# Retention heads moved from behind attention into the input projection of a two-block transformer kernel

## The chip, the cores and the metric

The program runs on one core of a Trainium2 chip. The time is the device time of one execution in microseconds (us), the median of several runs. A core has five engines with instruction queues of their own: TensorE (PE, matrix products; its weight loads are listed as PEld), VectorE (DVE), ScalarE (ACT), GpSimd (POOL) and SyncE (SP, which here only issues DMA transfers). They synchronise through semaphores. Products of PE land in eight PSUM banks.

## The reference

One transformer block with two mixers, followed by a second, larger block. The change lies in the first block only. Cut to that:

```python
xn = rms_norm(h, ln1_w)
proj = xn @ w_in                       # q, k, v of attention, gate, and rq, rk, rv, rg of retention
o_nsa = nsa_mixer(q, kc, vc, ks, vs, kw, vw, gate, ...)   # compressed + selected + windowed attention
o_ret = retention_mixer(rq, rk, rv, rg, ret_norm_w)
mix = concat([o_nsa, o_ret], -1)
h = h + mix @ w_out
h = h + relu(rms_norm(h, ln2_w) @ w_up) ** 2 @ w_down     # first block; the second follows

# retention, per head (4 heads, 64 wide in q and k, 128 wide in v), written without its chunks
w = (rope(rq) @ rope(rk).T) * decay    # decay[i, j] = gamma ** (i - j) * 64 ** -0.5 for i >= j, else 0
y = w @ rv
y = (y - mean(y)) * rsqrt(var(y) + eps) * ret_norm_w
o_ret = silu(rg) * y
```

The sequence has 512 tokens, the model is 1024 wide, all in float32.

## The kernel before

**Weights.** All large weight matrices come as one stream of tiles of 128 x 2048 elements (1 MB), 16 blocks of 128 columns each. SP loads a tile into one of two buffers `raw`; ACT writes its rounded part into `whi` (line 924, `hi_upto`); POOL writes the rest into `wlo` in four quarters (line 1437). PE does three products for each block (lines 442 to 444, or 485 to 487 where tokens are the rows of the result). ACT may overwrite `whi` only when PE has finished the tile two before, SP may overwrite `raw` only when POOL has finished the tile two before. ACT asks for a split in its own program order, between its other work.

**Input projection.** The list `WIN` names 23 chunks of 8 blocks (24 products each) and their order: compressed, plain and windowed keys and values, queries, gates, then rq, rk, rg, rv of retention. In each step `c` of the loop PE computes chunk `c`, then small products for the chunks before it (`post1`: sums of squares or transposes; `post2`: the rotation for rope, line 573) and, from c = 11 on, the compressed branch: `hidden` (line 582), `compressed_keys` (597), `compressed_values` (607), `compressed_scores` (618), `compressed_turn` (466). ACT takes every chunk out of its bank, DVE does the rope and the softmax of the compressed branch (`cmp_scores`, `cmp_probs`). Small products use the four banks of pool "T" in turn, the chunks the two of pool "G", outputs the two of pool "O": a product whose bank is still being read waits for it.

**Attention.** 128 units (4 token tiles x 8 heads x 2 branches) run through PE scores (663), DVE mask and maximum (1665), ACT exp (1107), DVE normalisation (1679), PE transposes (466), ACT copies (1118) and PE values (690), software-pipelined by hand. `mixed` (1689, 1691) splits the result of each token tile into `Bhi` and `Blo`; the last one stands behind all units.

**Retention.** Behind attention, each head: PE `rs` (line 714, four products of widths 512 to 128), DVE times `decay` into `RW` (1713), PE `ry` (725, ten products), DVE group norm (1721 to 1731) with a square root on ACT between (1127), DVE `YN` (1736), PE transposes `mixT` (466), DVE times gate and weight (1746), and the split into `Bhi`, `Blo` (1537, 1539). Two heads overlap. `decay` (1 MB) is loaded by SP once the last chunk is full.

**Behind it.** `mix_done` lets SP reload the residual `X` (2 MB, line 2400) and then go on with the weight tiles: tile 12 is loaded and split before attention, tile 13 and those after it are not. The output projection `wout` uses tiles 12 to 15, 48 products each.

## Time and profile before

| what | us |
|---|---|
| median of 3 runs | 1625.22 |
| fastest and slowest run | 1622.55, 1626.01 |
| profiled execution, span | 1627.1 |
| PE busy | 1502.4 (92%) |
| DVE busy | 893.7 (55%) |
| POOL busy | 645.8 (40%) |
| ACT busy | 583.0 (36%) |

The span runs from the first to the last instruction of the one execution that was profiled; it lies 1.9 us above the median of the timed runs. A timeline lists an engine's instructions in order of time, merged where equal ones follow each other; the bracket at a row's end says how long the engine had been idle before and which instruction let it go on. A float32 product shows as two instructions, so "x8" in line 714 is one head's four products. The granted PE clock is 1.00 at 2.4 GHz and 0.50 at 1.2 GHz. The busy time of an engine is an average over stages that have different limits, so the stretches are looked at one by one.

### The profile page before, as it was taken

The page shows a single profiled execution, that of the slowest core. Times are in us where ns is not written, and L with a number is a line of the kernel's source. Part 1 is how long each engine was busy: PE and PEld are TensorE (multiplying, and loading weights), DVE is VectorE, ACT ScalarE, POOL GpSimd, SP SyncE. Part 2 cuts the span into 40 slices and gives each one's busy share as a digit, 9 for nine tenths or more (in the row PEclk, how much of TensorE's full clock was granted, in tenths as well). Part 3 has the DMA queues.
Part 4 walks back from the last instruction along what each step waited for, and adds up shares of the span by engine and source line. Part 5 has one row for each costly group of instructions (what it writes and reads, how often), then busy time and mean ns, then how long its engine had stood idle before and what let it go on. Part 6 is the DMA issues. An engine that isn't in the chain of part 4 may idle for free. (4 is left out here: it accounts for less than half of the span.)

```text
span 1627.1 us, 19483 instructions
## 1 busy us (share of the span) xinstructions
PE 1502.4 (92%) x7136; PEld 1208.0 (74%) x7136; DVE 893.7 (55%) x1509; ACT 583.0 (36%) x858; POOL 645.8 (40%) x456
## 2 busy tenths in 40 slices
PE   5999988788989999997999899989996999999996
PEld 4776855667878878886878677768885888888885
DVE  4762378626977778477646245534647433332337
ACT  5332377116212121224334466353416332331231
POOL 2432300033644555563544223244542345445542
PEclk9999989899999999998899899899997999999998
DMA  7322000042654646220463533225322322333231
GB/s 292 105 78 72 30 24 2 1 168 100 209 202 155 220 152 235 79 95 31 160 133 111 155 136 136 91 81 189 139 78 78 104 92 90 104 104 104 78 104 52
DMA packets 48181, 185.70 MB, mean 114 GB/s; under 512 B 12960, under 2 KB 14112, under 8 KB 33248
## 3 DMA queue, kind: packets, MB, share of 16 engines
q1 hardware_dynamic: 30240, 165.53, 29.1%
q10 hardware_dynamic: 17856, 19.01, 4.2%
q8 instruction: 57, 0.93, 0.2%
q14 instruction: 28, 0.23, 0.0%
HBM read 169.71 MB, written 12.58 MB: 112 GB/s over the span
## 5 line engine op out<-in xcount | busy, mean ns | idle before, releaser
L1437 POOL TENSOR_TENSOR wlo<-raw,whi 128x512 fp32r<-128x512 f32 x448 | 640.2, 1460 | 948.8 <-ACT whi L924 948.6
L442 PE MATMUL bank<-Ahi,whi 128*128 128x512 f32 x1088 | 438.4, 403 | 13.6 <-DVE X L1506 6.8
L443 PE MATMUL bank<-Alo,whi 128*128 128x512 f32 x1088 | 429.2, 395 | 0.0
L444 PE MATMUL bank<-Ahi,wlo 128*128 128x512 f32 x1088 | 428.8, 394 | 0.0
L924 ACT ACTIVATE whi<-raw 128x2048 fp32r<-128x2048 f32 x113 | 216.8, 1918 | 270.3 <-PE bank L487 210.1
L442 PEld LDWEIGHTS bank<-Ahi,whi 128*128 128x128 f32 x1088 | 208.0, 191 | 62.4 <-issue 7.7
L443 PEld LDWEIGHTS bank<-Alo,whi 128*128 128x128 f32 x1088 | 208.2, 191 | 44.8 <-issue 2.4
L444 PEld LDWEIGHTS bank<-Ahi,wlo 128*128 128x128 f32 x1088 | 207.7, 191 | 44.3
L485 PE MATMUL bank<-whi,Bhi 128*128 128x512 f32 x496 | 195.3, 394 | 5.8 <-POOL wlo L1437 5.7
L486 PE MATMUL bank<-wlo,Bhi 128*128 128x512 f32 x496 | 194.5, 392 | 0.0
L487 PE MATMUL bank<-whi,Blo 128*128 128x512 f32 x496 | 194.5, 392 | 0.0
L485 PEld LDWEIGHTS bank<-whi,Bhi 128*128 128x128 f32 x496 | 94.2, 190 | 27.3 <-POOL wlo L1437 7.7
L487 PEld LDWEIGHTS bank<-whi,Blo 128*128 128x128 f32 x496 | 94.0, 189 | 19.6
L486 PEld LDWEIGHTS bank<-wlo,Bhi 128*128 128x128 f32 x496 | 94.0, 190 | 19.4
L2322 DVE TENSOR_SCALAR FG<-GP,par 128x512 f32<-128x512 f32 x22 | 12.0, 546 | 142.6 <-ACT GP L1418 142.6
L1781 DVE CUSTOM_DVE_ANT_0 junk<-adaw,cB 128x1024 f32<-128x1024 f32 x48 | 76.3, 1590 | 22.9 <-DMA adaw<-in_ada 17.6
L466 PE MATMUL bank<-con,N 128*128 128x128 f32 x128 | 25.4, 363 | 45.1 <-ACT N L943 22.7
L1145 ACT ACTIVATE G<-bank 128x512 f32<-128x512 f32 x32 | 19.1, 598 | 130.9 <-PE bank L444 130.9
L1990 DVE TENSOR_TENSOR G<-G 128x512 f32<-128x512 f32 x32 | 33.0, 1031 | 55.9 <-ACT G L1145 55.6
L466 PEld LDWEIGHTS bank<-con,N 128*128 128x128 f32 x128 | 20.8, 189 | 49.4 <-ACT N L945 24.2
L1317 ACT ACTIVATE stage<-bank,par 128x512 f32<-128x512 f32 x32 | 21.9, 683 | 87.1 <-PE bank L444 63.5
L1510 DVE TENSOR_TENSOR G<-bank,G2b 128x512 f32<-128x512 f32 x24 | 16.6, 692 | 63.3 <-PE bank L487 62.8
(380 smaller groups left out, 1929.4 us busy)
## 6 DMA issues: line engine op xcount, KB each, us to landing
raw<-in_ws SPq DMA_DIRECT2D x113, 1024.0 KB, 5.0
adaw<-in_ada SPq DMA_DIRECT2D x48, 512.0 KB, 4.7
spill<-stage ACTq DMA_DIRECT2D x32, 256.0 KB, 2.1
X<-in_x SPq DMA_DIRECT2D x8, 512.0 KB, 6.6
gates<-spill SPq DMA_DIRECT2D x16, 256.0 KB, 5.5
w1k<-in_w1k SPq DMA_DIRECT2D x1, 2048.0 KB, 16.5
w1v<-in_w1v SPq DMA_DIRECT2D x1, 2048.0 KB, 20.8
XM<-spill ACTq DMA_DIRECT2D x8, 256.0 KB, 4.4
```

Source lines behind the costliest of these rows:

```text
L442: pe.matmul(ps[:], wh, hi[:, k], start=(k == 0), stop=False)
L443: pe.matmul(ps[:], wh, lo[:, k], start=False, stop=False)
L444: ins = pe.matmul(ps[:], wl, hi[:, k], start=False, stop=(k == kn - 1))
L466: ins = pe.transpose(ps[0:cols, i * width:i * width + rows], s, ident[0:rows, 0:rows])
L485: pe.matmul(ps[:], h, wh, start=(k == 0), stop=False)
L486: pe.matmul(ps[:], h, wl, start=False, stop=False)
L487: return pe.matmul(ps[:], l, wh, start=False, stop=stop)
L924: act.activation(whi[n % 2][:], raw[n % RAW][:], ACT.Copy).then_inc(sem("hi_split"), 1)
L1317: act.activation(stage[k % 3][:], ps[:], ACT.Sigmoid if kind == "om" else ACT.Identity, bias=p_(f"b_{kind}", n)).then_inc(taken(name)[0], 1)
L1437: pool.tensor_tensor(wlo[slot][:, part], raw[slot][:, part], rd(whi[slot][:, part]), ALU.subtract).then_inc(sem("lo_split"), 1)
L1781: dve.tensor_tensor_reduce(junk[:], adaw[t % 3][:], cB[:], 1.0, 0.0, ALU.mult, ALU.add, mod[:, t:t + 1]).then_inc(sem("ada_used"), 1)
L1990: tt(r[:], r[:], r[:], ALU.mult).then_inc(sem("dve_step"), 1)
```

## The change

`WIN` is put in a new order: after the gate come rq0, rk0, rv0, rq1, rk1, rv1, rg0, rv2, rg1, rv3, rg2, rg3. `RET_AT = [15, 17, 19, 21]` gives the step at which each head starts. From c = 15 on PE computes the first half of a chunk (blocks 0 to 3), then a piece of retention, then the second half. Scores of head h come at step b, values at b + 1, the transposes at b + 3; the last head's transposes come inside attention. ACT takes one square root at each step b + 1. DVE multiplies with decay at b, does the group norm at b + 1 and the gate at b + 3, in place in `RG`; the four splits into `Bhi`, `Blo` alone stay behind attention. The compressed branch is shifted too: one `compressed_scores` in each of the steps 17 to 20 in place of two in 17 and 18, `hidden_rows` of DVE one step earlier and so on. ACT splits tile 13 ahead of attention, SP loads it earlier, reloads `X` once rope and the last transposes of rv are done, and goes on with tiles 14 and 15. `decay` is loaded right behind the masks. Buffers of attention move to the room of `Ahi` and `Alo`.

```diff
+RET_AT = [15, 17, 19, 21]
...
+            def retention_step(c):
+                for h, b in enumerate(RET_AT):
+                    if c == b:
+                        retention_scores(h)
+                    elif c == b + 1:
+                        retention_values(h)
+                    elif c == b + 3 and h < RET_H - 1:
+                        retention_turn(h)
...
+                elif c >= RET_AT[0]:
+                    ps, where = bank("G")
+                    blocks_of(ps, n, Ahi, Alo, range(4))
+                    retention_step(c)
+                    done(blocks_of(ps, n, Ahi, Alo, range(4, 8)), n, where)
...
-                elif c in (17, 18):
-                    compressed_scores(2 * c - 34)
-                    compressed_scores(2 * c - 33)
-                elif c in (19, 20):
+                if 17 <= c < 21:
+                    compressed_scores(c - 17)
+                if 19 <= c < 23:
                     compressed_turn(c - 19)
...
+                if u == 2:
+                    retention_turn(RET_H - 1)
...
+                if c - 1 in RET_AT:
+                    act.wait_ge(sem("rvar_ready"), A.due("rvar_ready"))
+                    act.activation(sd[:], sd[:], ACT.Sqrt).then_inc(sem("sd_ready"), 1)
...
+                if 17 <= c < 21:
+                    c_exp(c - 17)
+                if 19 <= c < 23:
+                    c_turned(c - 19)
...
+            hi_upto(last_tile(INDEX["wout.0.1"]))
...
+                if c in RET_AT:
+                    decayed(RET_AT.index(c))
+                if c - 3 in RET_AT[:-1]:
+                    retention_out(RET_AT.index(c - 3))
+                if c - 1 in RET_AT:
+                    group_norm(RET_AT.index(c - 1))
...
-                if c == 16:
+                if c == 15:
                     hidden_rows()
...
+            for h in range(RET_H):
+                split_to(Bhi[:, 4 + h], Blo[:, 4 + h], RG[:, h], "B_ready")
             dve.sem_inc(sem("mix_done"), 1)
...
-            n_win = last_tile(INDEX[WIN[-1]]) + 2
+            n_win = last_tile(INDEX[WIN[-1]]) + 3
...
+            sp.dma_start(decay[:], d["decay"].rearrange("p (a b) -> p a b", a=4)).then_inc(sem("decay_in"), 16)
...
-            sp.wait_ge(sem("mix_done"), L.due("mix_done"))
+            sp.wait_ge(sem("roped"), len(ROPED))
+            sp.wait_ge(*full("turn_rv3"))
```

ACT, from the end of the projection to the first exp of attention. `RG` and `F` take a chunk out of its bank, `RV` and `cT` take transposes out, `whi` is a weight split, `sd` the square root of the group norm, `Pr` the exp. Before:

```order
L924 ACTIVATE whi_51<-raw_49 128x2048 [waits full_G1,raw_in0]
L1051 ACTIVATE F_88<-bank 128x512 [waits full_G0]
L1014 ACTIVATE RV<-bank 128x4x128 [waits full_T3]
L1014 ACTIVATE RV<-bank 128x4x128 [waits full_T1]
L1029 ACTIVATE cT<-bank 128x256 [waits full_T0]
L1029 ACTIVATE cT<-bank 128x256 [waits full_T2]
L1107 ACTIVATE Pr_128,SUM<-sS_122,NM 128x128 [waits free_T3]
```

Now:

```order
L939 ACTIVATE whi_51<-raw_49 128x2048 [waits full_G1,raw_in0]
L1068 ACTIVATE RG<-bank 128x512 [waits full_T2,full_G0]
L1075 ACT_TABLE_LOAD
L1075 ACTIVATE sd<-sd 128x4 [waits rvar_ready]
L1044 ACTIVATE cT<-bank 128x256 [waits full_T1]
L939 ACTIVATE whi_52<-raw_50 128x2048 [waits full_G0,raw_in1]
L1122 ACT_TABLE_LOAD
L1122 ACTIVATE Pr_131,SUM<-sS_125,NM 128x128 [waits free_T2]
```

A square root, the split of tile 13 and two loads of function tables now stand between the last chunk and the first exp; two `RV` copies and one `cT` have moved ahead.

PE, the small products around chunk 21 of the changed kernel (the chunk's own products are left out, "..." stands for each half): `KCM` are compressed scores, `cP` compressed transposes, `RQ` retention scores of head 3, `F` the transposes of rv3.

```order
L616 MATMUL bank<-KCM,Q 128x32 [waits free_T3]
...
L616 MATMUL bank<-KCM,Q 128x32 [waits free_T0]
...
L464 MATMUL bank<-con,cP_115 128x128 [waits free_T1,cp_ready]
...
L633 MATMUL bank<-RQ,RK 128x512 [waits free_T2,roped]
L633 MATMUL bank<-RQ,RK 128x384 [waits free_T3]
L633 MATMUL bank<-RQ,RK 128x256 [waits free_T0]
L633 MATMUL bank<-RQ,RK 128x128 [waits free_T1]
...
L464 MATMUL bank<-con,F_86 128x128 [waits free_T2,free_G0]
```

Before, the scores of a retention head followed each other and the values directly, behind attention:

```order
L690 MATMUL bank<-PT_137,VT 64x128
L714 MATMUL bank<-RQ,RK 128x512 [waits free_T3]
L714 MATMUL bank<-RQ,RK 128x384 [waits free_T0]
L714 MATMUL bank<-RQ,RK 128x256 [waits free_T1]
L714 MATMUL bank<-RQ,RK 128x128 [waits free_T2]
...
L725 MATMUL bank<-RV,RW_140 128x128 [waits free_O0,rw_ready]
```

Each head's four scores now wait for the four "T" banks that the compressed branch filled last.

SP's transfers from the masks on. Before:

```order
L2391 DMA masks<-in_masks 128x1536 [waits full_T2,full_T1]
L2369 DMA raw_50<-in_ws 128x2048 [waits lo_split]
L2369 DMA raw_49<-in_ws 128x2048 [waits lo_split]
L2396 DMA decay<-in_decay 128x2048 [waits full_G0]
L2400 DMA X<-in_x 128x1024 [waits mix_done]
```

Now:

```order
L2402 DMA masks<-in_masks 128x1536 [waits full_T2,full_T1]
L2403 DMA decay<-in_decay 128x2048
L2380 DMA raw_50<-in_ws 128x2048 [waits lo_split]
L2380 DMA raw_49<-in_ws 128x2048 [waits lo_split]
L2380 DMA raw_50<-in_ws 128x2048 [waits lo_split]
L2410 DMA X<-in_x 128x1024 [waits full_T2,roped]
```

`decay` has moved ahead of tile 11, tile 13 ahead of `X`, and `X` no longer waits for the mixers.

## Rows read from the trace of the kernel before

**Rows 1.** busy time by stretch: us, PE, PEld, DVE, ACT, POOL, PE clock, DMA share, GB/s

```profile
147.80:201.50 53.70, 50.73 (x258) 41.34 (x258) 17.55 (x46) 16.08 (x24) 17.65 (x14) 0.94 0.14 50
201.50:291.10 89.60, 80.22 (x661) 49.30 (x659) 68.37 (x230) 67.99 (x198) 2.80 (x3) 0.92 0.04 13
291.10:331.50 40.40, 28.03 (x130) 22.88 (x129) 26.80 (x83) 0.89 (x5) 0.00 (x0) 0.77 0.00 1
331.50:389.50 58.00, 50.69 (x226) 41.08 (x224) 20.71 (x40) 18.91 (x36) 20.11 (x16) 0.96 0.31 118
389.50:1627.10 1237.60, 1165.54 (x5336) 959.37 (x5336) 677.10 (x998) 424.87 (x508) 556.94 (x384) 0.96 0.37 125
```

**Rows 2.** timeline of PE through the retention stage: start us, us, instruction [idle before <-releaser]

```profile
291.11 2.42 PE L714 MATMUL bank<-RQ,RK 64*128 64x512 f32 x8
...
314.11 0.66 PE L466 MATMUL bank<-con,YN 128*128 128x128 f32 x4 [1.38 <-DVEq L1741]
...
314.61 2.40 PE L725 MATMUL bank<-RV,RW 128*128 128x128 f32 x20
...
331.55 0.78 PE L485 MATMUL bank<-whi,Bhi 128*128 128x512 f32 x1
```

**Rows 3.** timeline of PE in the output projection

```profile
336.69 0.39 PE L485 MATMUL bank<-whi,Bhi 128*128 128x512 f32 x1
...
344.65 0.39 PE L487 MATMUL bank<-whi,Blo 128*128 128x512 f32 x1
...
348.31 0.50 PE L485 MATMUL bank<-whi,Bhi 128*128 128x512 f32 x1 [3.27 <-POOL wlo L1437]
```

**Rows 4.** timeline of DVE after attention

```profile
292.05 0.69 DVE L1691 TENSOR_TENSOR Blo<-bank,Bhi 128x512 fp32r<-128x512 f32 x1
...
304.47 1.36 DVE L1736 TENSOR_SCALAR YN<-bank,mv,sd 128x128 f32<-128x128 f32 x4
```

**Rows 5.** timeline of PE at the end of step 16

```profile
157.38 1.10 PE L607 MATMUL bank<-w2v,HVr 128*128 128x64 f32 x8 [2.97 <-DVE HVr L1587]
```

**Rows 6.** windows of two later stretches, columns as in Rows 1

```profile
159.00:162.60 3.60, 3.60 (x10) 2.79 (x10) 0.00 (x0) 0.00 (x0) 0.00 (x0) 0.53 0.00 0
206.80:221.50 14.70, 14.13 (x76) 8.08 (x76) 9.80 (x46) 9.57 (x40) 0.00 (x0) 0.54 0.01 2
```

**Rows 7.** timeline of ACT: table loads, a weight split

```profile
197.33 1.91 ACT L924 ACTIVATE whi<-raw 128x2048 fp32r<-128x2048 f32 x1
...
201.56 0.60 ACT L1051 ACTIVATE F<-bank 128x512 f32<-128x512 f32 x1 [2.32 <-PE bank L444]
...
204.02 0.40 ACT L1107 ACTIVATE Pr<-sS,NM 128x128 f32<-128x128 f32 x1
...
288.99 0.87 ACT L1118 ACTIVATE PT<-bank 128x384 f32<-128x384 f32 x2 [0.69 <-PE bank L466]
289.88 1.28 ACT L1127 ACT_TABLE_LOAD   x1
...
303.94 0.21 ACT L1127 ACTIVATE sd<-sd 128x4 f32<-128x4 f32 x1 [12.78 <-DVE sd L1728]
```

**Rows 8.** timeline of PE where attention begins

```profile
201.14 0.39 PE L444 MATMUL bank<-Ahi,wlo 128*128 128x512 f32 x1
...
206.08 0.71 PE L466 MATMUL bank<-con,Pr 128*128 128x128 f32 x2 [0.78 <-DVE Pr L1679]
```

**Rows 9.** timeline of DVE, one turn of the compressed branch

```profile
184.88 0.42 DVE L1612 TENSOR_REDUCE m<-cP 128x8 f32<-128x256 f32 x1 [3.52 <-ACT cP L1023]
...
187.68 0.70 DVE L1604 TENSOR_TENSOR cS<-cS,m 128x256 f32<-128x256 f32 x1
```

**Rows 10.** timeline of SP's queue: issue of the masks

```profile
143.59 0.37 SPq L2391 DMA_DIRECT2D masks<-in_masks  x1
```

**Rows 11.** instructions on tile decay: time of its transfer

```profile
DMA to landing us min/median/max: 4.8/4.8/4.8
```

**Rows 12.** timeline of POOL in the projection

```profile
169.27 5.18 POOL L1437 TENSOR_TENSOR wlo<-raw,whi 128x512 fp32r<-128x512 f32 x4 [14.89 <-ACT whi L924]
```

198 lines of the change are left out of this document (86 added, 112 removed).

## The prediction

> **What bounds the kernel now.** I read first the busy time by stretch, then PE's timeline where its share or its clock falls, then the timelines of the engines that it waits for there. PE is busy in 50.7 of 53.7 us of the late input projection, in 80.2 of 89.6 us of attention, and in 1165.5 of 1237.6 us of all that follows the output projection; in the retention stage it is busy in 28.0 of 40.4 us at a clock of 0.77, while ACT and POOL do almost nothing there [rows 1]. So PE sets the end nearly everywhere, and what this change can win is PE's waiting and half-speed time around retention. The stage takes 331.55 - 291.11 = 40.4 us from the first retention score to the first product of the output projection [rows 2]. In it each head is a chain over PE, DVE and ACT; PE stands idle for group norms, 1.38 us before the transposes at 314.11, and more for the last heads [rows 2]. All that lies after 389.5 us keeps its order, and I carry it over unchanged.
>
> **What goes.** (1) The whole stage: -40.4 us [rows 2]. (2) The output projection starts at half clock. Its first 12 products take 336.69 - 331.55 = 5.1 us [rows 2, 3]; the next 35 take 344.65 - 336.69 = 8.0 us, 0.227 us each, at which 12 would take 2.7. Worth -2.4 us if the clock is full then, 0 if not. (3) PE then waits 3.27 us for the low part of tile 13 [rows 3], which was loaded only behind the residual. Now tile 13 is split before attention, and tiles 14 and 15 lie in `raw`: -3.3 us. What is late next is tile 14's split; it may start when tile 12's products are done, 48 x 0.227 = 10.9 us into the stage, and needs 1.91 us on ACT [rows 7] and a quarter of POOL's 5.18 us [rows 12], 3.2 us together, with 10.9 us of products of tile 13 to hide it. (4) In step 16 PE waits 2.97 us for `HVr` [rows 5], which DVE wrote behind a rope chunk that itself waited for PE; `hidden_rows` now runs in step 15: -3.0 us. (5) Behind that wait 3.6 us ran at 0.53 of the clock [rows 6]: 3.6 x 0.47 = -1.7 us. Sum of what goes: 50.8 us.
>
> **What comes into the projection.** The same products, now between halves of chunks that are dense. At full clock a head's scores took 2.42 us, its values 2.40, its transposes 0.66 [rows 2]. Four heads, with three transposes in the projection: 9.7 + 9.6 + 2.0 = +21.3 us. The fourth transpose falls into the wait at the start of attention (below) and costs nothing there; without that cover 0.7. Two small items also move ahead of the last chunk's end, the transposes of rv3 and one of `cP`: about +0.7 us, by one transposition row [rows 2].
>
> Do the pieces wait? Values of head 0 come at the middle of step 16, 5.7 us or more behind their scores, and DVE's multiplication is under 3 us of work: hidden. Group norm on DVE now waits for a square root that ACT does after it has taken out the whole chunk. I count from the chunk's end: ACT copy 0.6, table load 1.28, root 0.21, then `YN` 1.36 and the handovers, so DVE is free 3.9 us behind the chunk's end [rows 4, 7]. Behind it in DVE's queue stand `cmp_probs` and `cmp_scores`, 184.88 to 188.38 = 3.5 us [rows 9]. So their first bank comes free 5.9 us behind the chunk's end, and ACT's exp and `cT` behind them (0.4 each, by the exp of [rows 7]) end at 8.1. PE needs those "T" banks for the next head's scores, from 4.5 us on (12 products of 0.227, and small ones that I put at 1.8, an estimate from their count): head 3's second product waits 0.4 us for a bank, its fourth, ready at 7.1, waits 1.0 for the bank of `cT`. For head 2 `cT` is not in that place, and the banks are just free. +1.4 us; bounds 0 (DVE a little faster) and 4 x 1.4 = 5.6 (every head held up).
>
> `decay` now leaves SP right behind the masks at 143.6 us [rows 10]. With tile 10, masks and `decay` 2.8 MB are under way; even if `decay` alone, 4.8 us to landing before [rows 11], starts only when those have needed as long again, it is there at some 153.5, while its first product is multiplied at about 151.5 and PE needs that bank at about 156: 0, at most 2 if the transfers go slower. POOL and the tile stream have room: POOL sat idle 14.89 us before tile 10 [rows 12], and each tile now lasts PE about 5 us longer. The residual's reload and tiles 14, 15 run during attention, where the DMA share is 0.04 [rows 1]: 0.
>
> **Start of attention.** Before, the first transposes of probabilities start at 206.08, and the last product of the projection ends at 201.53: 4.55 us [rows 8]. Now ACT has a longer list between: Silu copy to +0.75, table load (1.28) to 2.05, root to 2.3, `cT` to 2.7, split of tile 13 (1.91) to 4.6, table load to 5.9, two exps of 0.6 (0.4 and a read of the sum) to 7.1; DVE's normalisation makes it 7.8 [rows 7]. PE waits 7.8 - 4.55 = +3.2 us longer. DVE has its maxima done by then, and this is ACT's chain alone. Bounds 1 (banks and maxima run ahead and some is caught up) and 5. In this trace a table load begins as soon as the instruction before it has ended (289.86, load at 289.88), and does not sit out the wait of the instruction behind it, a root at 303.94 [rows 7]; so the other added loads mostly hide in waits. The Trainium skill, "ScalarE: Activation LUTs", section "What ACT_TABLE_LOAD costs", adds a drain of about 1.38 us to each switch besides the load; the trace shows the load alone, 1.28 us. By the page the two loads here would cost 2.8 us more and the time would be 1605.6; the measured row decides here.
>
> **End of attention.** PE used to go on with retention scores while DVE did the last `mixed`. Now the output projection waits for it: `Blo` ends at 292.74, against 291.11: with the handover +1.8 us [rows 2, 4]. The four splits behind it (1.2 us each) are wanted only 10.9 us later and hide. Sum of what comes: 21.3 + 0.7 + 1.4 + 3.2 + 1.8 = 28.4 us.
>
> **The sum.** -50.8 + 28.4 = -22.4 us. Against the profiled execution, whose span is 1627.1 us [rows 1], that gives 1604.7. The median of the runs lies 1.9 us below that span, so the same sum gives 1602.8 us. A change of 0.2%, 3.3 us, is about what a measurement of this kernel can tell from none.
>
> **The rivals.**
> (A) The clock dips in the projection. Light PE work did end in half clock here: behind the wait in step 16, and from 206.8 to 221.5 us at the start of attention (0.54) [rows 6]. The eight inserted pieces are short, narrow products with bank waits around. If each brought a stretch like the one of 3.6 us, it would cost 8 x 1.7 = 13.6 us, 1616.4 in all; for half of them 1609.6. Against it: the pieces stand between 12 dense products on either side, and attention, with a mean of 0.92 over 89.6 us and 14.7 us at 0.54, ran its equally small products at full clock for the rest [rows 1, 6]. The Trainium skill, "TensorE: Matmul & The Clock Gate", section "A second HAM failure mode: psum-queue depth-cycling", speaks for it: cycling through PSUM banks with micro-idles between groups made the clock swing in another kernel. Chance 0.2. The output projection's own half-clock start (2.4) belongs here.
> (B) Attention starts better. The 14.7 us at 0.54 lost up to 14.7 x 0.46 = 6.8 us. If the longer wait shifts the clock so that half of that goes: 1599.4 or somewhat less. Chance 0.1.
> (C) The chain through ACT is longer than I count. ACT's square roots and exps wait for DVE, and the weight splits stand behind them. 3 us more for each head give 1614.8. Chance 0.06.
> (D) Slower than before: PE falls to half clock with the first pieces in step 15 and stays there through chunks 15 to 22 and their pieces, since bank waits never let it run dense. Half clock takes 24 x 0.2 = 4.8 us more for each chunk and 5.3 for each head: 38 + 21 = 59 us, a time of 1662. It beats the gain of 22.4 once about 38% of that stretch runs so. For it: these same pieces held the clock only at 0.77 where they ran behind attention [rows 1]. Against it: before, the clock in this stretch averaged 0.94 [rows 1] and came back after each wait. Chance 0.03.
> (E) The order doesn't take retention off the path, because the banks and RW buffers chain heads to each other as before: then only items 3 to 5 remain and cover the new waits, about 1624. Chance 0.01; the pieces have a whole chunk between them.
>
> **Numbers.** Forecast 1602.8, with its own bounds 1597 to 1608: 0.60. A 0.20, B 0.10, C 0.06, D 0.03, E 0.01. To leave out no more than 2 in 10 the range takes in the milder half of A, all of B and the low side of C: 1596 to 1612. Faster by over 0.2% (below 1622): all but D and E, 0.96; within 0.2%: 0.01; slower: 0.03.
>
> **What would show it.** In the profile of the changed kernel: no stage between the last values of attention and the first product of the output projection, and an idle time of 1.5 to 2 us there put down to DVE's `Blo`; no wait for POOL's `wlo` in the output projection; the projection 18.7 us longer (21.3 + 0.7 + 1.4 - 3.0 - 1.7), which is wrong if it is over 24 or under 15; no wait for `HVr`; 7 to 8 us between the last chunk and the first transposes of probabilities; a clock of 0.94 or more in the projection. A clock below 0.9 there means A, below 0.7 D. If attention takes over 95 us, the start has been priced too low.

## The result: 0.65% faster, half of what was forecast

| what | before | changed |
|---|---|---|
| median of 7 runs, us | 1625.22 | 1616.29 |
| fastest and slowest run | 1618.93, 1635.36 | 1609.45, 1619.48 |
| ratio of the times, 95% interval | | 0.9935 (0.9911 to 0.9959) |
| profiled execution, span | 1627.1 | 1617.7 |

The change makes the kernel faster, but the time lies 13.5 us above the forecast of 1602.8 and outside its range of 1596 to 1612. The page of the changed kernel, its first line and part 1 for PE (busy us, share, instructions), shows PE nearly as busy as before (1502.4 us), so nearly all that was won is time in which PE stood idle:

```profile
span 1617.7 us, 19502 instructions
...
PE 1500.9 (93%) x7136; PEld 1205.5 (75%) x7136; DVE 898.2 (56%) x1509; ACT 597.5 (37%) x869; POOL 645.3 (40%) x456
```

The stretches of the changed kernel, in the columns of [rows 1]: late projection, attention, the gap behind it, output projection, the rest.

```profile
147.80:229.50 81.70, 76.71 (x393) 60.60 (x391) 38.69 (x116) 30.42 (x39) 19.92 (x16) 0.92 0.23 86
229.50:325.00 95.50, 82.43 (x655) 50.33 (x653) 72.42 (x236) 69.94 (x198) 4.94 (x4) 0.87 0.07 23
325.00:326.80 1.80, 0.04 (x3) 0.06 (x1) 1.38 (x2) 0.00 (x0) 0.00 (x0) 1.00 0.00 0
326.80:378.90 52.10, 49.12 (x224) 40.75 (x225) 23.39 (x45) 18.21 (x35) 15.10 (x12) 0.97 0.08 31
378.90:1617.70 1238.80, 1165.49 (x5336) 959.93 (x5336) 680.17 (x998) 425.12 (x509) 556.91 (x384) 0.96 0.37 125
```

The retention stage of 40.4 us is gone; 1.8 us of waiting stand in its place. The late projection now contains retention's products, but it also has 5.0 us in which PE is idle (81.70 - 76.71) and a clock of 0.92, and attention takes 95.5 us instead of 89.6.

Four landmarks can be read off PE's timeline in every kernel here: the end of the last projection product, the start of the first transposes of probabilities (`Pr`), the end of attention with the start of `wout`, and the start of the first product of the first feed-forward block (FF1). Their differences, with the forecast rebuilt from its own terms:

| from, to | before | changed | difference | forecast |
|---|---|---|---|---|
| start to last projection product | 201.53 | 229.55 | +28.0 | +18.7 |
| to first `Pr` transposes | 4.55 | 8.15 | +3.6 | +3.2 |
| to the end of attention | 85.11 | 87.31 | +2.2 | 0 |
| to the first product of `wout` | 40.36 | 1.76 | -38.6 | -38.6 |
| to the first product of FF1 | 58.02 | 52.13 | -5.9 | -5.7 |
| **sum: start to FF1** | 389.57 | 378.90 | **-10.7** | **-22.4** |
| FF1 to the end | 1237.5 | 1238.8 | +1.3 | 0 |

10.7 of 1625 us is 0.66%, and the ratio of the timed runs says 0.65%. Up to FF1 the miss is thus 11.7 us: 9.3 in the projection, 2.2 in the units of attention, 0.4 in the start of attention, less 0.2 in the output projection. The other 1.8 of the 13.5 us lie behind FF1 (1.3) and in the distance from the span to the median (1.4 us here, 1.9 before), and no experiment is about them. PE's timeline of the changed kernel shows the places:

```profile
153.54 1.08 PE L595 MATMUL bank<-HK,w2k 128*128 128x62 f32 x4 [3.87 <-DVE RW L1637]
...
210.58 1.12 PE L633 MATMUL bank<-RQ,RK 64*128 64x512 f32 x2
212.06 1.34 PE L633 MATMUL bank<-RQ,RK 64*128 64x384 f32 x4 [0.36 <-DVE cS L1609]
214.16 0.79 PE L633 MATMUL bank<-RQ,RK 64*128 64x128 f32 x2 [0.76 <-ACT cT L1044]
...
237.70 0.48 PE L464 MATMUL bank<-con,Pr 128*128 128x128 f32 x1 [2.01 <-DVE Pr L1738]
...
326.77 0.47 PE L483 MATMUL bank<-whi,Bhi 128*128 128x512 f32 x1 [1.76 <-DVEq L1763]
```

First, a wait of 3.87 us in step 15, behind which stands DVE's multiplication of the first head with `decay`. Then two bank waits in step 21, 0.36 and 0.76 us, among the scores of head 3. Then the start of attention, 237.70 - 229.55 = 8.15 us. Last, the wait of 1.76 us for the split of the last `mixed`. DVE's timeline shows what step 15 waits for: DVE is idle for 8.83 us ahead of the multiplication, and the transfer ends that wait. Its first part is PE's, since the scores start only at 144.31; with `decay` there in time (first experiment) the multiplication started at 145.62, so 7.1 us of it are the transfer's.

```profile
142.93 0.94 DVE L1575 TENSOR_TENSOR RK<-RK,F 128x512 f32<-128x512 f32 x1
152.71 2.40 DVE L1637 TENSOR_TENSOR RW<-bank,decay 128x512 f32<-128x512 f32 x4 [8.83 <-DMA decay<-in_decay]
```

SP's queue issued tile 10, the masks and `decay` one behind the other, and `decay`, whose transfer alone took 4.8 us [rows 11], landed 8.4 us behind its issue:

```profile
143.35 0.34 SPq L2380 DMA_DIRECT2D raw<-in_ws  x1
143.79 0.37 SPq L2402 DMA_DIRECT2D masks<-in_masks  x1
144.22 0.42 SPq L2403 DMA_DIRECT2D decay<-in_decay  x1
```

```profile
DMA to landing us min/median/max: 8.4/8.4/8.4
```

And in three windows the clock was half (1.2 GHz) for the whole time, although PE had hardly an idle moment in the first two:

```profile
154.40:159.40 5.00, 5.00 (x14) 3.94 (x14) 1.19 (x6) 2.02 (x2) 2.64 (x3) 0.50 0.00 0
214.90:220.90 6.00, 6.00 (x17) 4.73 (x17) 2.19 (x7) 1.00 (x2) 0.00 (x0) 0.50 0.00 0
234.80:258.20 23.40, 20.29 (x100) 11.71 (x100) 16.45 (x67) 14.15 (x58) 3.98 (x4) 0.50 0.13 46
```

The first window stands behind the wait for `decay`, the second behind the bank waits of step 21, and both are put where the 12 products of a half chunk begin. The clock itself had fallen a little earlier, between 152.5 and 153.0 us (a mean of 0.63), inside the wait for `decay`, and between 214.0 and 214.5 (0.57), at the end of the second bank wait. The 12 products took 5.2 and 5.3 us, where 12 at full clock take 2.7. The third is the start of attention: 20.8 us of it lie behind the first `Pr` transposes. Before, it was 13.7 of the 14.7 us of [rows 6].

### The profile page after: what moved, and what is told of

Same layout as the page of the kernel before. It is cut to its first block and busy times, and to the rows that moved or that the text cites. A ratio compares the mean times of both kernels' runs of the same rounds, so it can differ in the third digit from the quotient of the medians.

```text
span 1617.7 us, 19502 instructions
## 1 busy us (share of the span) xinstructions
PE 1500.9 (93%) x7136; PEld 1205.5 (75%) x7136; DVE 898.2 (56%) x1509; ACT 597.5 (37%) x869; POOL 645.3 (40%) x456
## 5 line engine op out<-in xcount | busy, mean ns | idle before, releaser
L442 PEld LDWEIGHTS bank<-Ahi,wlo 128*128 128x128 f32 x1088 | 207.5, 191 | 44.5
L485 PEld LDWEIGHTS bank<-whi,Blo 128*128 128x128 f32 x496 | 93.9, 189 | 19.7
L1327 ACT ACTIVATE stage<-bank,par 128x512 f32<-128x512 f32 x32 | 21.9, 683 | 89.6 <-PE bank L442 64.9
## 6 DMA issues: line engine op xcount, KB each, us to landing
w1v<-in_w1v SPq DMA_DIRECT2D x1, 2048.0 KB, 20.8
```

The costliest lines, as they stand in the source:

```text
L442: ins = pe.matmul(ps[:], wl, hi[:, k], start=False, stop=(k == kn - 1))
L485: return pe.matmul(ps[:], l, wh, start=False, stop=stop)
```

## The experiments

Three edits to the changed kernel are aimed at one of these places each; then come all three together, one part of the change alone in the kernel before, and kernels on what is left in attention. The ratio in each row is to runs of the kernel before that were made beside it. Their medians were 1625.86 for the first four experiments, 1626.47 for the repetition of the change, tile 13 and the added products, 1626.12 for "all three, again" and "without root first", 1624.85 for the two without an early split. "Units" is the time from the first `Pr` to the end of attention, "half" how much of it was at half clock.

| kernel | last projection product | first `Pr` | units | half | `wout` starts | FF1 starts | median us | ratio (95%) |
|---|---|---|---|---|---|---|---|---|
| before | 201.53 | 206.08 | 85.1 | 13.7 | 331.55 | 389.57 | | |
| changed | 229.55 | 237.70 | 87.3 | 20.8 | 326.77 | 378.90 | 1616.29 | 0.9935 (0.9911, 0.9959) |
| the same again | 228.49 | 236.65 | 87.3 | 20.7 | 325.72 | 377.83 | 1613.50 | 0.9914 (0.9886, 0.9942) |
| decay early | 221.17 | 229.32 | 86.1 | 15.8 | 317.14 | 369.62 | 1606.21 | 0.9876 (0.9853, 0.9898) |
| root first | 225.57 | 233.18 | 87.3 | 19.7 | 322.27 | 374.37 | 1611.66 | 0.9888 (0.9849, 0.9928) |
| split late | 225.98 | 233.09 | 86.9 | 16.7 | 321.71 | 374.19 | 1612.25 | 0.9921 (0.989, 0.9952) |
| all three | 217.89 | 222.84 | 87.6 | 19.3 | 312.17 | 364.27 | 1600.06 | 0.9840 (0.9815, 0.9865) |
| all three, again | 218.93 | 223.89 | 86.9 | 16.7 | 312.53 | 365.02 | 1601.61 | 0.9830 (0.98, 0.986) |
| without root first | 222.53 | 229.64 | 87.4 | 17.8 | 318.75 | 370.87 | 1609.46 | 0.9889 (0.9865, 0.9913) |
| before, tile 13 early | 203.70 | 210.72 | 85.9 | 15.3 | 337.05 | 391.50 | 1626.24 | 0.9989 (0.9969, 1.001) |
| all three, 12 products | 217.87 | 223.96 | 86.2 | 13.7 | 311.87 | 363.96 | 1602.38 | 0.9846 (0.9818, 0.9874) |
| all three, 24 products | 218.27 | 227.09 | 86.7 | 10.2 | 315.55 | 367.63 | 1602.83 | 0.9851 (0.9823, 0.9878) |
| all, split behind attention | 216.77 | 221.70 | 86.3 | 17.1 | 309.76 | 361.84 | 1603.09 | 0.9858 (0.9826, 0.989) |
| change, split behind attention | 226.53 | 233.64 | 86.5 | 20.4 | 321.88 | 374.00 | 1614.94 | 0.9929 (0.9888, 0.997) |

### The load of decay, one tile earlier

```diff
-            tiles(2, 11)
+            tiles(2, 10)
             for w in range(2):
...
-            tiles(11, n_win)
+            tiles(10, n_win)
```

> The changed kernel, but SP issues masks and decay before weight tile 10 instead of behind it (both wait only for the two hidden products, done at about 127.5 us; tile 10 waits for POOL until 143 us). Theory L (late landing): in the changed kernel decay lands 8.8 us after DVE asks for it, PE waits 3.87 us at the end of step 15 and then runs 154.4 to 159.6 us at half clock. Without the late landing both go: the projection ends 3.9 + 2.5 = 6.4 us earlier, at about 223.2 us instead of 229.55. Rival P (pieces): the half clock there comes from the short, narrow retention products themselves; then only the 3.9 us go and a stretch of half clock stays in steps 15 to 17. Rival W: the wait moves to the next bank and nothing is gained.

The last projection product ends at 221.17, 8.4 us earlier than in the changed kernel, 7.3 earlier than in its repetition, and 2.0 earlier than was expected. SP's queue now issues masks and `decay` 16 us earlier:

```profile
127.86 0.34 SPq L2402 DMA_DIRECT2D masks<-in_masks  x1
128.25 0.43 SPq L2403 DMA_DIRECT2D decay<-in_decay  x1
```

There is no wait for `decay`, and the clock stays full from 140 to 200 us although the pieces of three heads stand in that stretch (columns of [rows 1]):

```profile
140.00:200.00 60.00, 60.00 (x331) 47.04 (x328) 31.26 (x86) 23.68 (x34) 18.13 (x15) 1.00 0.15 53
200.00:221.10 21.10, 19.98 (x99) 15.45 (x98) 10.83 (x33) 7.90 (x10) 5.24 (x5) 0.92 0.43 149
```

The bank waits of step 21 are still there, and so is a half clock behind them, but a shorter one (207.5 to 210.9 us, inside the second window; 214.1 to 220.9 in the changed kernel):

```profile
205.23 1.34 PE L633 MATMUL bank<-RQ,RK 64*128 64x384 f32 x4 [0.35 <-DVE cS L1609]
207.34 0.64 PE L633 MATMUL bank<-RQ,RK 64*128 64x128 f32 x2 [0.76 <-ACT cT L1044]
```

So the late `decay` cost its 3.87 us of waiting and the half clock behind it, and the shorter half clock in step 21, 3.4 us instead of 6.8, gave the 2 us that had not been expected. The late `decay` is the largest single part of the miss, and the pieces do not bring the half clock by themselves.

### The square root ahead of the chunk on ACT

```diff
             for c, n in enumerate(WIN):
+                if c - 1 in RET_AT:
+                    hi_upto(last_tile(INDEX[n]) + 1)
+                    act.wait_ge(sem("rvar_ready"), A.due("rvar_ready"))
+                    act.activation(sd[:], sd[:], ACT.Sqrt).then_inc(sem("sd_ready"), 1)
                 ps = take(n)
...
-                if c - 1 in RET_AT:
-                    act.wait_ge(sem("rvar_ready"), A.due("rvar_ready"))
-                    act.activation(sd[:], sd[:], ACT.Sqrt).then_inc(sem("sd_ready"), 1)
```

> The changed kernel, but in steps 16, 18, 20 and 22 ACT takes the square root of the group norm before it waits for the chunk, not after it. Theory B (banks): in step 21 PE waits 0.36 us for a bank of the compressed scores and 0.76 us for one of cT, because DVE's group norm stands behind ACT's root, and then runs 214 to 221 us at half clock. With the root ready some 3 us earlier both waits go, and with them the half clock: 1.1 + 3.3 = 4.4 us. Attention starts 1.5 us earlier too (table load and root leave ACT's chain there): from the last chunk's end to the first transposes of probabilities 6.6 us instead of 8.15. Rival P: the half clock at 214 us comes from the small products of steps 17 to 21 and stays when the waits are gone: 1.1 + 1.5 us only.

The root is done before the chunk is full, so DVE's group norm and the compressed branch behind it come earlier, and the banks are free in time. PE's timeline has all eight instructions of head 3's scores in one row of 2.42 us, the length of [rows 2], and the window from behind the wait for `decay` to the end of the projection is at full clock without idle time:

```profile
211.35 2.42 PE L633 MATMUL bank<-RQ,RK 64*128 64x512 f32 x8
```

```profile
162.00:225.50 63.50, 63.50 (x355) 50.87 (x355) 36.32 (x109) 28.21 (x38) 15.33 (x13) 1.00 0.24 83
```

The projection ends 4.0 us earlier than in the changed kernel, of which the two waits are 1.1. The start of attention gained only 0.5 us (7.61 against 8.15, where 6.6 was expected): ACT's timeline shows why. The load for the square root has left the stretch, but another one came in its place, since the chunk `RG` is taken out with a function (Silu) of a different table:

```profile
225.07 0.20 ACT L1051 ACTIVATE sd<-sd 128x4 f32<-128x4 f32 x1 [3.84 <-DVE sd L1653]
225.29 1.28 ACT L1072 ACT_TABLE_LOAD   x1
226.59 0.60 ACT L1072 ACTIVATE RG<-bank 128x512 f32<-128x512 f32 x1
```

### The split of tile 13 inside attention

```diff
-            hi_upto(last_tile(INDEX["wout.0.1"]))
...
             for u in range(len(UNITS) + 4):
+                if u == 8:
+                    hi_upto(last_tile(INDEX["wout.0.1"]))
                 if u < len(UNITS):
                     exps(u)
```

> The changed kernel, but ACT splits tile 13 between units 7 and 8 of attention and not ahead of unit 0. Theory A (ACT's chain sets the start of attention): the first transposes of probabilities come 1.9 us earlier, 6.2 us behind the last chunk instead of 8.15; what attention as a whole gains lies between 0 (the split costs the same 1.9 us inside, where ACT is as busy as PE) and 1.9 us plus a shorter stretch of half clock. Rival: DVE or the banks set the start, and nothing moves.

The start of attention takes 7.11 us instead of 8.15, a gain of 1.0 for a split of 1.90, where 1.9 was expected. What comes next is DVE: `YN`, which waits for the root, and the maxima behind it. The projection, which this edit does not touch, ended 3.6 us earlier. Its waits were all there, 3.98, 0.36 and 0.76 us, but the half clock behind the one for `decay` was shorter (154.2 to 157.6 us), and behind the bank waits there was none; the window of step 21 behind them is at full clock:

```profile
213.70:225.90 12.20, 12.20 (x69) 10.40 (x70) 5.56 (x18) 4.39 (x5) 4.99 (x4) 1.00 0.47 173
374.20:1605.10 1230.90, 1165.03 (x5338) 958.87 (x5336) 676.19 (x997) 424.63 (x507) 556.82 (x384) 0.96 0.37 125
```

The second row of it, FF1 to the end, shows 1230.9 us for the same instructions that took 1238.8 in the changed kernel. So the span of one execution doesn't measure an edit of a few us here; the landmarks and the timed runs do.

### All three together

> The changed kernel with all three edits (decay earlier, root first, split of tile 13 inside attention). If theories L, B and A hold together: 6.4 + 4.4 + 1.5 to 3.4 us off, a profiled span near 1617.7 - 13 = 1604 to 1605 us, which is what was forecast for the change. If the half clock comes from the pieces themselves (rival P): 3.9 + 1.1 + 3 = 8 us, near 1610.

Measured: 1600.06 us; a second time, on another chip, 1601.61. FF1 starts 14.6 and 13.9 us earlier than in the changed kernel, where 13 were expected. In both profiles the whole late projection with all eight pieces is at full clock; here is the first (late projection, attention, FF1 to the end):

```profile
140.00:217.80 77.80, 77.80 (x424) 61.66 (x423) 42.23 (x120) 33.42 (x46) 23.46 (x19) 1.00 0.23 82
217.80:310.40 92.60, 81.21 (x655) 49.49 (x653) 73.37 (x236) 69.56 (x197) 4.95 (x4) 0.89 0.07 24
364.30:1593.00 1228.70, 1158.74 (x5336) 952.63 (x5336) 678.85 (x998) 425.12 (x508) 556.51 (x384) 0.97 0.37 126
```

PE is busy in 77.80 of 77.80 us. ACT's timeline at the start of attention has two loads left, and the gap is 4.95 us:

```profile
217.39 0.21 ACT L1051 ACTIVATE sd<-sd 128x4 f32<-128x4 f32 x1 [3.85 <-DVE sd L1653]
217.61 1.28 ACT L1072 ACT_TABLE_LOAD   x1
218.90 0.60 ACT L1072 ACTIVATE RG<-bank 128x512 f32<-128x512 f32 x1
219.79 1.28 ACT L1121 ACT_TABLE_LOAD   x1
221.09 0.40 ACT L1121 ACTIVATE Pr<-sS,NM 128x128 f32<-128x128 f32 x1
```

> All three edits once more, unedited, on the same chip as the one above. Theory: again no half clock before attention in spite of the eight retention pieces, the projection ends at 218 us and the first product of the up-projection starts at 364 us within 1 us; what is left of differences in the span lies behind that and is not of the change.

The repetition says the same: ratio 0.983 (0.98 to 0.986), the last projection product at 218.93, FF1 at 365.02. The two executions of this one kernel thus differ by 1.0 us at the end of the projection and 0.8 at FF1, and smaller differences at these landmarks carry no weight.

### Without the root's move

Decay early and split late, the root back in its place.

> Decay early and the late split, but the square root where the change has it. Against the kernel with all three edits this leaves out the root alone. Theory B (banks): PE waits again 0.4 and 0.8 us in step 21, the half clock behind it may come (it stood there in three of four such profiles: the first and the control of the change, and decay early, not with the late split), and the projection ends 1.1 to 4.4 us later than the 217.89 us with all three. Rival: the root's place is worth nothing and the two agree within 0.5 us.

The projection ends at 222.53 instead of 218.93, 3.6 us later, and the waits of 0.36 and 0.76 us and the half clock behind them (210.0 to 213.2) are back. Against the first profile of all three (217.89) it is 4.6 us. 1.1 us of waits and some 1.7 us of half clock make 2.8 of these 3.6 us; the rest is not explained beyond the 1.0 us between the two profiles of all three. Attention starts 7.11 us behind the last chunk instead of 5.0.

### Tile 13 alone, in the kernel before

```diff
-            n_win = last_tile(INDEX[WIN[-1]]) + 2
+            n_win = last_tile(INDEX[WIN[-1]]) + 3
...
             c_turned(3)
+            hi_upto(last_tile(INDEX["wout.0.1"]))
```

> The kernel before, with one part of the change alone: SP loads tile 13 ahead of attention and ACT splits it before unit 0; retention, residual and all else as before. Theory S (the split is worth the wait that it removes): the 3.27 us wait for POOL in the output projection goes, and the start of attention costs at most 1.9 us more, which is taken back if ACT is not what attention waits for; in all 1.4 to 3.3 us off 1627.1. Rival R: tile 14, whose load stands behind 2 MB of residual at mix_done, is late instead, and nothing is gained.

The wait for `wlo` of [rows 3] goes and the output projection gets 3.6 us shorter (54.45 instead of 58.02), but the split now stands ahead of the first exp, and PE waits 3.25 us for the first `Pr`, where it waited 0.78 [rows 8]:

```profile
210.72 0.47 PE L466 MATMUL bank<-con,Pr 128*128 128x128 f32 x1 [3.25 <-DVE Pr L1680]
```

Attention takes 92.95 us instead of 89.66. FF1 starts 1.9 us later than before, because the projection ended 2.2 us later: the half clock behind the wait for `HVr` lasted from 157.8 to 164.6 us here, and from 159.0 to 162.5 before. The ratio, 0.9989 (0.9969 to 1.001), shows no change, where 1.4 to 3.3 us had been expected. So this part of the change, as it was placed, gives back at the start of attention (3.3 us) nearly all that it wins in the output projection (3.6 us).

### The change a second time

> The changed kernel once more, unedited, as a control beside the others. Stall for decay in step 15 again 3.9 us with a stretch of half clock behind it. Whether the half clock in step 21 comes again is open: with the same waits (0.36 and 0.76 us) it stood in the first profile and with decay early, and not in the run with the late split. If it is missing here, the end of the projection lies at 226 us and not at 229.55.

The same picture: PE waits 3.84 us in step 15, the clock is half from 151.5 to 158.3 and from 212.9 to 219.8 us, FF1 starts at 377.83.

### Products in the gap at the start of attention

The first 20 us of attention at half clock follow a gap in which PE does little. These two kernels add 12 or 24 products of 128 x 512, whose result is overwritten, behind the last head's transposes.

```diff
                 if u == 2:
                     retention_turn(RET_H - 1)
+                    first_o.append(bank("O"))
+                    pe.wait_ge(sem("lo_split"), 4 * 12 + 1)
+                    for _ in range(12):
+                        pe.matmul(first_o[0][0][:], whi[0][:, 0:P], whi[0][:, 0:S], start=True, stop=True)
```

> The kernel with all three edits, and 12 products of 128 x 512 more, whose result is overwritten, right behind the last retention transposes at the start of attention, where PE waits for the first exps (they add 2.7 us of PE work into a gap of about 5 us). Theory C (the gap brings the half clock): attention runs at half clock for some 20 us from its start in every run so far, because PE has little to do in the first microseconds; with the gap filled the stretch is shorter or gone and attention, 92.5 us from the last chunk's end, shortens by up to 5 us. Rival U: the first units themselves (products of 128 columns with waits of 0.3 to 0.8 us) bring the half clock, and the time stays or grows by what sticks out.

> As before, with 24 products, 5.5 us, which covers the gap wholly and may stick out by 1 us. Theory C: at least the same gain as with 12, less what sticks out. Rival U: no shorter stretch of half clock, 0 to 2 us slower than with all three edits alone.

With 12 products the clock was full for the first 10 us and half for the next 14, instead of 20:

```profile
217.90:228.00 10.10, 7.95 (x52) 5.45 (x50) 7.38 (x33) 8.32 (x25) 0.00 (x0) 1.00 0.31 107
228.00:242.00 14.00, 12.82 (x69) 7.18 (x68) 10.31 (x39) 9.50 (x35) 4.95 (x4) 0.51 0.23 75
```

With 24 it was half for 10.2 us. But the half clock came later, it did not stay away, and attention from the last projection product on took 92.24 and 95.52 us where it took 92.52 and 91.84 without the fill. From the first `Pr` on it is 86.15 and 86.7 instead of 87.6 and 86.9 us: the shorter half clock is worth 1.4 us at most, and the fill takes that back. The timed medians, 1602.38 and 1602.83, are no better than 1600.06.

### No split ahead of or inside attention

The units of attention are longer than before in every kernel, also where the half clock is as short as before (12 products: 86.2 against 85.1). DVE's timeline of the changed kernel shows one pair of normalisations (`Pr`) that takes 2.43 us where the next pair takes 0.73:

```profile
236.44 2.43 DVE L1738 TENSOR_SCALAR Pr<-Pr,MX,GT 128x128 f32<-128x128 f32 x2
239.77 0.73 DVE L1738 TENSOR_SCALAR Pr<-Pr,MX,GT 128x128 f32<-128x128 f32 x2
```

POOL's timeline has its four quarters of tile 13 over just that pair; the pair ends at 238.87, POOL at 238.79:

```profile
233.85 4.94 POOL L1447 TENSOR_TENSOR wlo<-raw,whi 128x512 fp32r<-128x512 f32 x4 [4.94 <-ACT whi L939]
```

In the kernel before, POOL is done with tile 12 at 204.3 us, ahead of the first `Pr`, and does nothing in the rest of attention. So two last kernels leave out the line that splits tile 13 early, one from all three edits together, one from the change alone; ACT then splits it right behind its last work in attention.

```diff
-            hi_upto(last_tile(INDEX["wout.0.1"]))
```

> The kernel with all three edits, but with tile 13 split neither ahead of attention nor inside it: ACT splits it right behind its last work of attention, where PE still has 48 products of tile 12 (10.9 us) before it needs the first part. This decides what lengthens the units of attention. Theory Q (POOL against DVE): in every kernel with an early split, the two DVE instructions `Pr` that run beside POOL's four `wlo` quarters took 2.4 to 2.65 us for the pair instead of 0.73, and end when a quarter ends. By it, with no POOL work in attention, the slowest `Pr` is 0.55 us as before, the time from the first `Pr` transposes to the end of attention goes from 87.6 to 85.1 to 85.6 us, the output projection stays within 0.5 us of 52.1, and the first product of FF1 comes at about 362 us instead of 364.3 (or 365.0 in the repetition); in time about 1598.5, 2 us less than 1600.06 and 1601.61. Theory G (the longer gap ahead of attention makes the half clock longer, and that costs the 2 us): the gap here is 4.95 us as with all three, so the units stay at 87 to 87.6 us and nothing is gained. Theory C (the split is wanted earlier than I think): a wait for `wlo` of 1 to 3 us in the output projection takes the gain back.

> The changed kernel with one edit: the line that splits tile 13 ahead of attention is left out, so that ACT splits it behind attention; the late `decay`, the bank waits and the root stay. Theory Q (POOL against DVE): the start of attention goes from 8.15 us to about 6.3 (half of the 1.90 of the split on ACT, as with the late split, and 0.85 for the first `Pr`, which no longer waits for a quarter of POOL), the units from the first `Pr` transposes on from 87.3 to 85.1 to 86 us; FF1 starts about 3 to 4 us earlier than at 378.90, apart from what the half clock in the projection varies by (3 us), and the time is 1611 to 1613 us. Theory G (half clock behind a long gap): the gap is 1 us shorter only, the units stay at 87 us or more, FF1 starts 1 us earlier, 1615 us.

The instructions on `Pr`, from the changed kernel and from the change without its early split (durations in ns: shortest, median, longest):

```profile
L1738 DVE TENSOR_SCALAR Pr<-Pr,MX,GT x64: 345/478/1210, 236.4 to 321.1; 128x384 f32<-128x384 f32 x24, 128x128 f32<-128x128 f32 x16, 128x256 f32<-128x256 f32 x16, 128x512 f32<-128x512 f32 x8
```

```profile
L1736 DVE TENSOR_SCALAR Pr<-Pr,MX,GT x64: 345/447/548, 233.2 to 316.2; 128x384 f32<-128x384 f32 x24, 128x128 f32<-128x128 f32 x16, 128x256 f32<-128x256 f32 x16, 128x512 f32<-128x512 f32 x8
```

The long ones are gone. Without the early split of the change alone the units take 86.5 us instead of 87.3 at nearly the same half clock (20.4 and 20.8 us), so 0.8 us is put down to the collision. From all three together they go from 87.6 and 86.9 to 86.3. Both lie between what theory Q expected (85.1 to 85.6, and 85.1 to 86) and what theory G did (87 or more): the collision is real and is not the whole, and the rest goes, as far as the profiles tell, with the half clock (below).

FF1 starts at 361.84 and 374.00, where 362 and "3 to 4 us earlier than 378.90" were expected, but that is in part luck, for the projection, which these edits do not touch, ended earlier too. From the last projection product to FF1 it is 145.1 us, against 146.4 and 146.1 with all three, and 147.5, against 149.35 in the changed kernel: 1.0 to 1.3 and 1.9 us for the missing early split. The output projection stays at 52.1 us, so the split behind attention is not late. The start of attention did not get shorter than with the late split (7.11, not 6.3): DVE's chain ends the wait there. The timed medians do not show the gain: 1614.94 us where 1611 to 1613 was expected, and 1603.09 against 1600.06 and 1601.61. The intervals overlap, and which of these versions is best is not settled.

## Why the prediction was wrong, point by point

**The loads on SP: the step that failed.** The prediction had `decay` landing at some 153.5 us and its first product at about 151.5, and called the cost "0, at most 2". The landing was right: 144.22 + 8.4 = 152.6. The other end was not. In the trace before, the products of step 15, in whose middle the scores of head 0 now stand, run from 140.73 to 146.47 us, and those of step 16 from 147.80 to 153.55; the 151.5 lies in step 16. In the changed kernel the scores start at 144.31, DVE could have multiplied at 145.62, 7.1 us before the data was there, and PE needed the bank at 149.67 and not at 156, and stands for 3.87 us. The two times that the sum had for the use of `decay` were both some 6 us too late, about one step; how they came about, the prediction doesn't say. The margin that was left, 156 against 153.5, was less than half a step and would have been worth a second look: one tile earlier in SP's order and the wait is gone.

**The half clock behind waits: a term left out.** The prediction took off 3.6 us at 0.53 of the clock behind the wait of 2.97 us in step 16 [rows 5, 6] as won (-1.7), and put no such term beside the waits that it added itself. Two stretches of 5.0 and 6.0 us at 0.50 lost 2.5 and 3.0 us. With the idle time of 3.87 and 1.12 that makes 10.5 us where the forecast had 1.4: 9.1 of the 9.3 us. The windows of the kernels with decay early, root first and all three show that each goes when its wait goes. The other way round it is not fixed: behind the wait for `decay` the half clock came in all five profiles that have it, behind the bank waits in four of six, and it lasted 3.4 to 6.8 us.

**A second half clock that goes: overlooked.** The kernel before has another such stretch in its projection, with no wait of PE ahead of it. It begins 0.9 us behind the compressed scores of step 17, which that kernel computes for two token tiles at once (16 products, 32 instructions), and costs 3.4 x 0.5 = 1.7 us; the second execution of that order, tile 13 alone, has it too (171.4 to 174.8 us). PE's timeline and the window of the stretch, from the kernel before:

```profile
165.57 2.82 PE L618 MATMUL bank<-KCM,Q 64*128 64x32 f32 x32
```

```profile
169.30:172.70 3.40, 3.40 (x9) 2.67 (x9) 1.50 (x2) 0.00 (x0) 3.40 (x3) 0.50 0.00 0
```

The changed kernel computes them for one token tile in each step, 1.55 us each, and none of its profiles has a half clock behind them. So the change won 1.7 us more than the forecast listed, if it is these products that bring it; no run isolates them, and the same number of products in step 18 (175.61) brought none.

**Rival A** gave 1609.6 to 1616.4 us, and the time lies there. Its reckoning, a stretch for each inserted piece or for half of them, is refuted: 77.8 us at full clock with all eight in place. What it names beside the pieces, bank waits around them, did bring one of the two stretches, at one piece; the other came behind `decay`, which it doesn't name. The forecast's reason against it, dense products on either side, held as long as nothing waited. So that the time fell into A's bounds is mostly luck. The Trainium skill, "TensorE: Matmul & The Clock Gate", section "A second HAM failure mode: psum-queue depth-cycling", names small idle times between groups as what makes the clock swing. The bank waits of step 21 mostly agree with it: half clock behind 0.36 and 0.76 us in four of the six profiles of the new order that have them, in none of the six that don't. The stretch at 169.3 us of the kernel before has no idle time of PE ahead of it that the trace shows (6.20 of 6.20 us busy from 163.0 to 169.2).

**The pieces.** 2.42 us for scores, 2.40 for values, as read from [rows 2]; the term of +21.3 stands. With every wait gone, the projection takes 217.89 - 201.53 = 16.4 us more than before, where pieces and moved transposes less the two items won in step 16 give 21.3 + 0.7 - 3.0 - 1.7 = 17.3, and 15.6 with the second half clock taken off. The repetition, at 218.93, has 17.4.

**Bank waits.** 1.4 forecast, 1.12 measured, in the place that was named (head 3, step 21) and put down to the same instructions, `cmp_scores` and `cT`. The mechanism was right: with the root ahead of the chunk both waits go. The first one ends on `cS`, the second on `cT`.

**Start of attention.** 7.8 forecast, 8.15 measured. ACT's timeline of the changed kernel has the chain as it was counted:

```profile
229.59 0.60 ACT L1068 ACTIVATE RG<-bank 128x512 f32<-128x512 f32 x1 [5.74 <-PE bank L442]
230.20 1.28 ACT L1075 ACT_TABLE_LOAD   x1
231.49 0.21 ACT L1075 ACTIVATE sd<-sd 128x4 f32<-128x4 f32 x1
231.61 0.36 ACT L1044 ACTIVATE cT<-bank 128x256 f32<-128x256 f32 x1
231.87 1.90 ACT L939 ACTIVATE whi<-raw 128x2048 fp32r<-128x2048 f32 x1
233.79 1.28 ACT L1122 ACT_TABLE_LOAD   x1
235.08 0.40 ACT L1122 ACTIVATE Pr<-sS,NM 128x128 f32<-128x128 f32 x1
```

Table loads of 1.28 us start 0.01 to 0.02 us behind the instruction before and the next one starts at their end. The drain of some 1.38 us that the Trainium skill, "ScalarE: Activation LUTs", section "What ACT_TABLE_LOAD costs", adds to each switch is not there; with it the gap would be 10.9 us. The size was nearly right with an error in it: the first `Pr` took 1.21 us instead of 0.36, 0.85 us of collision with POOL (below), so ACT's chain without it was 7.3. Whether the split belonged there at all was not asked; the kernels with the late split and with the split behind attention show that it can stand elsewhere.

**The units of attention** took 87.3 us from the first `Pr` on, against 85.1, where the forecast had no term. Two things make it, as far as the profiles tell. One is the collision of DVE's `Pr` with POOL's quarters: 0.8 us by the change with and without its early split, at nearly equal half clock. The other is the longer half clock, 20.8 us instead of 13.7: the change without the early split has no collision, 20.4 us of half clock and 86.5 us, so 1.4 us for 6.7 us, 0.2 for each; decay early, with the collision, has 15.8 us and 86.1, so 1.25 us less than the changed kernel for 5 us less. Together 2.2. These are pairs of single executions, and the others scatter around them by some 0.5 us: all three with the split behind attention has 86.3 us at 17.1, which is 0.35 for each, and with 24 products it is 86.7 us at only 10.2. So the second part is an estimate and not shown. The Trainium skill, "GPSIMD Engine Reference", section "1. Specifications", says that POOL shares its SBUF interfaces with VectorE, with contention for DVE instructions in a two-port mode or with two SBUF inputs; the trace agrees as far as `Pr`, which goes from SBUF to SBUF, is held (1.21 us for 0.36) and the mask instruction, which reads a bank, is not (0.29 us). It does not show in which mode `Pr` ran, and `Pr` reads one tensor. The prediction priced tile 13's split as 1.9 us of ACT, and did not ask what POOL, which follows it, does beside DVE; nor did rival B, which let the longer gap shift the clock for the better.

**End of attention and output projection.** +1.8 forecast, 1.76 measured. The row names line 1763, where DVE raises the semaphore `B_ready` behind the last `Blo`, which ran until 326.57. Stage, `HVr`, `wlo` wait and the half-clock start of `wout`: all gone, 58.02 - 52.13 = 5.9 us against 5.7. These terms carried the gain.

**The signs given beforehand.** "The projection 18.7 us longer, wrong if it is over 24": 28.0. "If attention takes over 95 us, the start has been priced too low": 95.5, of which 0.4 was the start and 2.2 the units. Both were the right alarms. The clock of the late projection, 0.92, fell short of the 0.94 asked for.

**Which version is best.** All three edits on top of the change: 1600.06 and 1601.61 us, ratios 0.984 and 0.983, better than both kernels. They come to what was forecast for the change alone, for partly different reasons: the start of attention costs 0.4 us there instead of 3.6.

## What to carry to other kernels

When a step is moved ahead, list for each thing it reads the time of its landing and the time it is asked for, both taken from rows of the same step, and price a wait on PE with the half clock that may stand behind it, here 0 to some 3 us on top of 1 to 4 us of waiting. An instruction moved "into a gap" of a side engine is free only if the gap is not on the chain that ends the wait of the main engine; tile 13's split cost about as much in front of the first exp as it saved later (3.3 and 3.6 us in the kernel before), and where it follows attention the output projection is as short without it (52.1 us). Ask also which other engines that step sets to work, and beside whom. Where spans of single executions differ by more than the edit, compare at the last landmark that the edit can touch.

## What the runs showed of the hardware that was not expected

- The half clock came behind as little as 0.36 + 0.76 us of waiting within 3 us of short score products, and then lasted 3.4 to 6.8 us, through products with no idle time between them. In two of six such profiles it did not come, so it is not a fixed price. A wait of 3.27 us in the output projection before [rows 3], between long runs of dense products, had none behind it. And it is not waits alone: in both profiles of the old order the clock was half for 3.4 us in dense products, 0.9 and 0.8 us behind 16 score products of 32 columns, without a wait of PE (from 169.3 and 171.4 us on).
- At the start of attention the clock is half for 10 to 24 us in every kernel, in products of 128 columns with PE busy in 20.29 of 23.40 us in the changed one. By the pairs above it cost some 0.2 to 0.35 us for each us of it there (an estimate). Dense products ahead of it postpone and shorten this, and do not prevent it.
- A DVE normalisation of 128 x 128 took 1.21 us instead of 0.36 beside POOL's `wlo` quarters and ended with one of them; the mask and maximum instructions of 0.29 us, which read a bank, kept their time. With the split behind attention it was DVE's splits of `RG` that ran 1.36 and 1.66 us instead of 0.43 and 0.69, off PE's path.
- A transfer of 1 MB that took 4.8 us alone [rows 11] took 8.4 us behind 1.75 MB issued 0.4 and 0.9 us earlier. With only the masks shortly ahead of it (the kernel with decay early) it took 6.4 us, and 6.7 and 6.5 in the two profiles of all three edits.
- The same instructions from FF1 to the end took 1228.7 to 1245.2 us in different executions, 1.3%. That is 16.5 us, more than any single edit moved the time of the changed kernel, so a span is no measure of an edit here.
